# A hybrid encoder layer rewritten as two concurrent instruction chains, FFN and attention

## The chip, the cores and the metric

The kernel runs on the eight cores of one Trainium2 chip, one sequence of the batch per core, with no traffic between cores. The metric is the device time of the slowest core in microseconds. Each core has TensorE (PE, matmul; PEld is its weight load), VectorE (DVE), ScalarE (ACT), GpSimd (POOL) and SyncE (SP), which each work through a list of instructions in order and wait for one another on semaphores. DMAs are started from the SP and POOL lists.

## The reference, cut to what matters

```python
x = LN1(alpha*x + 0.5*SwiGLU_1(x))        # (4096, 1024) per core; D_FF = 2816
P = x @ W_in                              # columns split into heads
o_gla = swish(gg) * RMSNorm(GLA(q, k, v, log_a))       # 4 heads, chunked, a state per head
# DSA, per query t: an indexer picks 256 keys, then softmax attention over them, 8 heads of 64
s     = relu(einsum('bqhd,bsd->bqhs', q_idx, k_idx))   # 8 index heads of 64
score = einsum('bqh,bqhs->bqs', w_idx, s)              # -inf where the key's chunk of 64 lies later
idx   = top_k(score, 256)
o_dsa = softmax(q k[idx]^T / 8) v[idx]
x = LN2(alpha*x + concat(o_gla, o_dsa) @ W_out)
x = LN3(alpha*x + 0.5*SwiGLU_2(x))
```

## The kernel before, in words

The 4096 tokens are cut into eight stages `s` of 512. A stage runs three parts one after the other, on the same tiles: the first FFN, the mixing part, the second FFN. Instructions are recorded by helpers into one list per engine in the order of the program (`Sched.add`, L76), and waits are worked out from the buffers read and written; so the order on each engine is the order in which the code below calls them. Because a helper records each operation, the profile's lines are helper lines: L290 is every matmul, L293 every transpose, L296 and L300 ACT, L302 to L314 DVE (and the POOL additions), L331 the weight DMA.

**FFN** (`ffn`, L403). 22 chunks of gate and up weights: 16 matmuls of 512 columns into two PSUM banks, Silu on ACT into `rh`, one multiplication on DVE into `aT`. Then 12 chunks for the down matrix, 176 matmuls into four banks, eight additions on DVE into the residual `res`. That is 528 matmuls of 512 columns. Then `layer_norm` on four tiles of 128 tokens; the activations are transposed for the next part by `to_xT` as f32. All weights come through one ring of three slots of 512 KB (`ring`, `w_next`), loaded by POOL's DMA from f32 in HBM and cast on the way, in every stage anew.

**Mixing part.** `projection` (L440): 16 chunks of `W_in`. Then for each 128 queries (`t4`; `qb` is their number, 0 to 31, and N = 128(qb+1) keys are admissible): `gla`; `dsa_select`, which scores all keys (per 512 keys and index head one matmul of 512 columns with a zero-padded 128-row operand `qz`, an eviction with Relu to bf16 on ACT or DVE in turn, and a second matmul that sums the heads) and then finds the threshold of the 256th score by bisection on DVE: 32 MAX8, then 12 times a counting pass over N columns and two tiny operations, then a pass that writes a mask of 0 and -30000 into `mb`; `dsa_attend`, which for each 128 keys and four heads adds the mask by a matmul with the identity, two matmuls of 256 columns, an Exp on ACT, and four matmuls of 65 columns with the probabilities as weights; `omix_to_xT`, a transpose. Then `wout`. The loop at L761 calls `gla` and `dsa_select` of the next 128 queries before `dsa_attend` of these. `K`, `V` and the indexer's keys of the whole sequence stay in SBUF.

The eight PSUM banks are shared by all parts. `barrier_bigb` (L435) separates the parts, as `aT`, `qz`, `qbd` and the masks share one buffer, `bigb`.

## Time and profile before

| | |
|---|---|
| median of 3 runs | 6321.32 us (6312.03 to 6363.74) |
| profiled execution, slowest core's span | 6357.3 us, 0.6% above the median |
| spans of the eight cores | 6277.2 to 6357.3 us, mean granted clock 0.797 to 0.809 |
| PE / DVE / ACT / POOL busy | 64% / 46% / 28% / 14% |
| eight mixing parts, 16 FFNs | 3714.8 us, 2635.5 us |

An engine's busy share is an average over parts with different limits, so the rows below split the span into those parts. The boundaries are the DVE memset of L437 (start of a mixing part), the one of L782 (its end) and the output DMA of L787 (end of a stage). TensorE's granted clock is given as a share of 2.4 GHz.

### The profile page before, as it was taken

How to read it: one execution, taken by the hardware profiler on the slowest of the kernel's cores; microseconds unless marked ns; L12 is line 12 of the kernel's file. 1: busy time of each engine (PE TensorE's matmuls, PEld its weight loads, DVE VectorE, ACT ScalarE, POOL GpSimd, SP SyncE). 2: the span in 40 equal slices, each digit the busy share in tenths (PEclk: the TensorE clock that was granted, in tenths of full speed). 3: DMA queues.
4: the chain of work that ended last, by engine and by line, in shares of the span. 5: the costliest groups of instructions: out<-in, count | busy, mean ns of one | idle time of the engine just before them, and what ended most of it. 6: DMA issues, size and time to landing. Idle time of an engine off the chain costs nothing.

```text
span 6357.3 us, 75864 instructions; the slowest of 8 cores (6277.2 to 6357.3 us)
## 1 busy us (share of the span) xinstructions
PE 4094.2 (64%) x23635; PEld 2173.5 (34%) x24032; DVE 2896.6 (46%) x5721; ACT 1804.0 (28%) x3372; POOL 860.8 (14%) x891
## 2 busy tenths in 40 slices
PE   7538753766547764677746776468764657766657
PEld 3323332433333332333424333343332333333443
DVE  2252137223652257422774226862157842267841
ACT  1221132212331133311433113441133531135531
POOL 3201120112002210112101221002220011210001
PEclk9769876887769877888878887789876878877767
DMA  8408840674217730375302763007830027630016
GB/s 133 70 14 133 145 64 7 103 140 72 34 30 135 127 64 1 59 147 93 57 4 51 147 97 57 1 14 133 146 57 7 8 45 148 100 57 1 8 27 109
DMA packets 213589, 452.23 MB, mean 71 GB/s; under 512 B 12880, under 2 KB 12880, under 8 KB 213200
## 3 DMA queue, kind: packets, MB, share of 16 engines
q0 software_dynamic: 193664, 373.34, 37.4%
q1 hardware_dynamic: 19536, 74.01, 3.6%
q8 instruction: 206, 3.38, 0.2%
q14 instruction: 183, 1.50, 0.1%
HBM read 803.82 MB, written 16.78 MB: 129 GB/s over the span
## 4 chain that ended last, share of the span: by engine, by line
PE 38%; DVE 31%; DMA 13%; issue 8%; ACT 7%; DVEq 1%; POOL 1%; ACTq 0%; POOLq 0%; another core or an unknown queue 0%; SPq 0%
PE ps L290 37%; DVE sb_bigb L311 14%; DMA sb_ring<-ws 13%; DVE sb_seg L651 3%; ACT sb_res L296 2%; DVE sb_res L305 2%; DVE sb_small L314 1%; ACT sb_PT L296 1%; PE ps L293 1%; DVE sb_gb L311 1%; ACT sb_acc L296 1%; DVE sb_small L387 1%; DVE sb_gb L309 1%; DVEq L153 1%; DVE sb_small L386 1%
## 5 line engine op out<-in xcount | busy, mean ns | idle before, releaser
L290 PE MATMUL ps<-sb_xT,sb_ring 128*128 128x512 bf16 x6628 | 1561.2, 393 | 378.5 <-DMA sb_ring<-ws 352.4
L331 POOL DMA_DIRECT2D sb_ring<-ws x712 | 509.7, 716 | 4892.6 <-PE ps L290 4558.8
L290 PEld LDWEIGHTS ps<-sb_xT,sb_ring 128*128 128x128 bf16 x6784 | 668.1, 101 | 1267.0 <-issue 594.8
L311 DVE TENSOR_SCALAR_CACHE_REDUCE sb_bigb<-sb_acc,sb_small 128x384 bf16<-128x384 f32 (+29 forms) x360 | 916.6, 2546 | 44.6 <-DVE sb_small L314 1.7
L305 DVE TENSOR_TENSOR sb_bigb<-sb_rh,ps 128x512 bf16<-128x512 f32 x352 | 242.1, 688 | 1240.0 <-PE ps L290 1209.3
L290 PE MATMUL ps<-sb_ring,sb_bigb 128*128 128x512 bf16 x2760 | 630.3, 382 | 51.3 <-DMA sb_ring<-ws 30.5
L296 ACT ACTIVATE sb_PT<-ps 128x512 bf16<-128x512 f32 x1056 | 595.8, 597 | 159.5 <-PE ps L290 146.2
L296 ACT ACTIVATE sb_rh<-ps 128x512 f32<-128x512 f32 (+1 forms) x416 | 233.8, 564 | 1239.7 <-PE ps L290 1208.9
L290 PE MATMUL ps<-sb_gb 128*128 128x512 bf16 (+3 forms) x1131 | 444.2, 402 | 203.5 <-DVE sb_gb L309 188.8
L290 PE MATMUL ps<-sb_Kix,sb_bigb 128*128 128x512 bf16 (+3 forms) x1120 | 452.1, 416 | 89.9 <-ACT sb_rh L300 59.9
L293 PE MATMUL ps<-sb_cf,sb_omix 128*128 128x128 f32 x240 | 45.3, 334 | 719.6 <-DVE sb_omix L305 719.5
L311 DVE TENSOR_SCALAR sb_gb<-ps,sb_wabs 128x512 bf16<-128x512 f32 (+3 forms) x576 | 401.9, 706 | 136.8 <-PE ps L290 99.3
L296 ACT ACTIVATE sb_gb<-ps,sb_wabs 128x512 bf16<-128x512 f32 (+3 forms) x576 | 367.4, 651 | 294.7 <-PE ps L290 239.0
L290 PE MATMUL ps<-sb_bigb,sb_Kc 128*128 128x256 bf16 x2112 | 416.8, 280 | 8.6 <-issue 1.3
L290 PEld LDWEIGHTS ps<-sb_ring,sb_bigb 128*128 128x128 bf16 x2816 | 272.2, 98 | 397.8 <-issue 112.5
L314 DVE SCALAR_TENSOR_TENSOR sb_res<-ps,sb_res 128x512 f32<-128x512 f32 (+1 forms) x256 | 133.9, 554 | 551.5 <-PE ps L290 551.4
L290 PE MATMUL ps<-sb_ring,sb_xT 128*128 128x256 bf16 (+1 forms) x3072 | 342.8, 272 | 53.0 <-DMA sb_ring<-ws 48.2
L293 PE MATMUL ps<-sb_cf,sb_res 128*128 128x128 f32 x544 | 131.2, 423 | 375.4 <-POOL sb_res L305 223.2
L290 PE MATMUL ps<-sb_ident,sb_bigb 128*128 128x512 bf16 x924 | 361.4, 391 | 0.0
L290 PEld LDWEIGHTS ps<-sb_ring,sb_xT 128*128 128x128 bf16 x3072 | 289.0, 100 | 110.0 <-issue 68.5
L290 PE MATMUL ps<-sb_Vc,sb_PT 128*128 128x65 bf16 x4224 | 310.8, 196 | 16.9 <-ACT sb_PT L296 15.0
L305 POOL TENSOR_TENSOR sb_res<-sb_res,sb_gb 128x1024 f32<-128x1024 f32 x96 | 224.5, 2339 | 541.3 <-DVE sb_res L305 541.3
(94 smaller groups left out, 3360.3 us busy)
## 6 DMA issues: line engine op xcount, KB each, us to landing
sb_ring<-ws POOLq DMA_DIRECT2D x712, 512.0 KB, 6.5
sb_gb<-lnp SPq DMA_DIRECT2D x48, 512.0 KB, 5.5
sb_res<-x SPq DMA_DIRECT2D x8, 2048.0 KB, 15.0
out<-sb_res SPq DMA_DIRECT2D x8, 2048.0 KB, 10.7
sb_omix<-x SPq DMA_DIRECT2D x14, 512.0 KB, 8.1
sb_rh<-x SPq DMA_DIRECT2D x14, 512.0 KB, 7.1
sb_cf<-cf SPq DMA_DIRECT2D x1, 592.0 KB, 4.6
```

The lines of the kernel that those rows point to most:

```text
L153: handle.wait_ge(sems[d.eng], d.sigcount)
L290: S.add("pe", lambda e: e.matmul(out, lhsT, rhs, start=start, stop=stop, skip_group_check=skip), reads, writes)
L293: S.add("pe", lambda e: e.transpose(out, in_, identf), list(reads) + [cfB], writes)
L296: S.add("act", lambda e: e.activation(out, in_, func, bias=bias, scale=scale), reads, writes)
L305: S.add(eng, lambda e: e.tensor_tensor(out, in0, in1, op), reads, writes)
L309: S.add(eng, lambda e: e.tensor_scalar(out, in0, s1, None, op0), reads, writes)
L311: S.add(eng, lambda e: e.tensor_scalar(out, in0, s1, s2, op0, op1, accum_out=accum), reads, writes)
L314: S.add("dve", lambda e: e.scalar_tensor_tensor(out, in0, scalar, in1, op0, op1), reads, writes)
L331: S.add("pool", lambda e: e.dma_start(out=ring[:, slot, :], in_=src, max_dma_last_dim=4096), reads=[], writes=[ringB[slot]], dma=ringB[slot])
L386: S.add("dve", lambda e: e.bn_stats(st6[:, 0:6], res[:, t4, 0:512]), [resB[t4]], [sB])
L387: S.add("dve", lambda e: e.bn_stats(st6[:, 6:12], res[:, t4, 512:1024]), [resB[t4]], [sB])
L651: S.add("dve", lambda e, g=g: e.max(seg8[:, g, :], segv[:, g, :]), [accB], [bf("seg%d" % g)])
```

## The change

The kernel is recorded as five streams instead of one order: F (both FFNs), P (projections, GLA, `wout`), S (scoring), B (bisection), T (mask transposes and attention). `Sched.order` keeps the order inside a stream on each engine and merges the streams into one fixed list per engine, by a list scheduling with assumed durations and the priorities `PRIO`. FFN uses PSUM banks 0 to 3 and weight ring `ringF` (3 slots); attention uses banks 4 to 7 and `ringA` (4 slots). While the mixing part of stage `s` runs, the first FFN of stage `s+1` and the second FFN of stage `s-1` are in the F stream. The parts hand their results on through HBM (`x1_d`, `x2_d`, `kv_d`).

- Weights: the first use of a chunk loads and casts f32 from HBM by POOL's DMA and writes the bf16 chunk back to HBM (`wb_d`); later uses load bf16 by SP's DMA.
- Activations come as bf16 from HBM by POOL's DMA (`load_xT`) and are transposed in bf16; `layer_norm` has its power on POOL, one DVE pass, and both the multiplication and the addition on POOL.
- Silu becomes Tanh on ACT and one more DVE operation per chunk (and the factor 0.5 moves into constants).
- Scoring: matmuls with 64 rows, two heads at a time in the two halves of the array's rows (`par`), for 32 queries of four heads each; the head sum has 32 output partitions per matmul. Three of four evictions are on ACT.
- The last pass of the bisection writes 0 or 3e38; PE transposes these masks in bf16, ACT copies them to `maskT`.
- Attention: 256 queries at a time; logits with 64 rows, two heads in the two halves; Exp; then the mask by a DVE minimum (`tt ... ALU.min`) on the exps; then value matmuls and matmuls with ones (for the denominators), each with 64 output partitions and 256 columns. `K` and `V` are loaded per head pair from HBM, 256 KB per 512 keys.
- A reciprocal of 128x256 and a multiplication per head pair and 256 queries; the result lands transposed, so that `omix_to_xT` goes away for it.

The core of the diff (helpers with costs for the planner, layouts of weights and the unchanged bodies left out):

```diff
+PRIO = {
+    "pe": ["T", "P", "S", "B", "F"],
+    "act": ["F", "T", "P", "S", "B"],
+    "dve": ["F", "T", "P", "S", "B"],
+    "pool": ["P", "T", "S", "B", "F"],
+    "sp": ["T", "P", "F", "S", "B"],
+}
...
+    def order(self):
...
+                    st = max(t, free[e])
+                    if e == "act" and op.tab is not None and op.tab != table[0]:
+                        st += 1300.0
+                    key = (st, prio[e].index(k[1]))
+                    if best is None or key < best[0]:
+                        best = (key, k, op, st)
...
+        def issue(self):
...
+            if wbuf.w is None:
+                src = ws_d[c]
+                S.add("pool", lambda e: e.dma_start(out=dst, in_=src, max_dma_last_dim=4096), [], [self.bufs[slot]],
+                      dma=ds("%sp%d" % (self.name, slot)), nbytes=1 << 20)
+                dma("sp", wb_d[c], dst, [self.bufs[slot]], [wbuf], ds("%ss%d" % (self.name, slot)), 1 << 19)
+            else:
+                dma("sp", dst, wb_d[c], [wbuf], [self.bufs[slot]], ds("%s%d" % (self.name, slot)), 1 << 19)
...
+    def load_xT(pre, xb, src_d, srcB, s, xT, bank):
+        for t4 in range(4):
+            row = s * 4 + t4
+            sl = t4 % 2
+            xbuf = bf("%sxb%d" % (pre, sl))
+            dma("pool", xb[:, sl, :], src_d[row * 128:(row + 1) * 128, :], [srcB(row)], [xbuf], ds("%sxb%d" % (pre, sl)), 1 << 19)
+            b = bank()
+            for c in range(8):
+                trb(psb[b][:, c * 128:(c + 1) * 128], xb[:, sl, c * 128:(c + 1) * 128], [xbuf], [PB[b]])
+            cp("dve" if t4 % 2 else "act", xT[:, :, t4 * 128:(t4 + 1) * 128],
+               psb[b].rearrange("p (a t) -> p a t", a=8), [PB[b]], [bf("%sxT%d" % (pre, c)) for c in range(8)])
...
+        rsq(rstd, va, 1, [sB], [sB])
+        ts("dve", z, z, mv[:, 0:1], rstd, ALU.subtract, ALU.mult, [sB, zB], [zB], fast=True)
+        tt("pool", z, z, g, ALU.mult, [zB, gB], [zB])
+        tt("pool", z, z, b, ALU.add, [zB, gB], [zB])
...
-            act(rh[:, sl, :], ps[bg][:], AF.Silu, [PB[bg]], [rhB[sl]])
-            tt("dve", aT[:, fc, :], rh[:, sl, :], ps[bu][:], ALU.mult, [rhB[sl], PB[bu], bigB], [aTB[fc]])
+            act(rhF[:, sl, :], ps[bg][:], AF.Tanh, [PB[bg]], [rB], scale=0.5)
+            stt(rhF[:, sl, :], rhF[:, sl, :], 1.0, ps[bg][:], ALU.add, ALU.mult, [rB, PB[bg]], [rB])
+            tt("dve", aT[:, fc, :], rhF[:, sl, :], ps[bu][:], ALU.mult, [rB, PB[bu]], [aTB[fc]])
...
+        def hsum(kt, ncol, gp, slots):
+            hb = 7
+            for par in range(2):
+                for gi in range(2):
+                    g = gp * 2 + gi
+                    mm(ps[hb][g * 32:(g + 1) * 32, 0:ncol], dg[:, par * 4 + g, :], rel[:, slots[gi * 2 + par], 0:ncol],
+                       par == 0, par == 1, [DB, bf("rel%d" % slots[gi * 2 + par])], [PB[hb]], frac=0.5)
...
+                        mm(ps[bank][:, 0:ncol], qz[rows, t4 * 4 + g, :, :].rearrange("p m c -> p (m c)"),
+                           Kix[rows, kt * 512:kt * 512 + ncol], True, True, [qzB, kb], [PB[bank]], frac=0.5)
...
+                        if n % 4 == 3:
+                            ts("dve", rel[:, rs_, 0:ncol], ps[bank][:, 0:ncol], wa, 0.0, ALU.mult, ALU.max, [PB[bank], wB_], [rB])
+                        else:
+                            act(rel[:, rs_, 0:ncol], ps[bank][:, 0:ncol], AF.Relu, [PB[bank], wB_], [rB], scale=wa)
...
+                for j in range(2):
+                    for par, b in ((0, bX), (1, bY)):
+                        rows = slice(par * 64, (par + 1) * 64)
+                        kc = (u * 2 + j) * 128
+                        mm(ps[b][:, j * 256:(j + 1) * 256], kvs[rows, sl, kc:kc + 128], qd[rows, pr, q0:q0 + 256],
+                           j == 0, j == 1, [kvB[sl], qdB], [PB[b]], frac=0.5)
...
+                    act(p, ps[b][:], AF.Exp, [PB[b]], [pB_], scale=0.125)
+                    tt("dve", p, p, mT, ALU.min, [pB_, mTB], [pB_], fast=True)
...
+                for j in range(2):
+                    for den in range(2):
+                        for par in range(2):
+                            vc = 512 + (u * 2 + j) * 128 + par * 64
+                            lhs = onesb[:] if den else kvs[:, sl, vc:vc + 64]
+                            mm(ps[ob_][par * 64:(par + 1) * 64, den * 256:(den + 1) * 256], lhs,
+                               PT[:, pts[par], j * 256:(j + 1) * 256],
...
+            S.add("dve", lambda e: e.reciprocal(rd[:], ps[ob_][:, 256:512]), [PB[ob_]], [rB], cost=2300)
+            tt("dve", hT[:, 4 + pr, q0:q0 + 256], ps[ob_][:, 0:256], rd[:], ALU.mult, [PB[ob_], rB], [hTB[4 + pr]])
...
+    for k, u in f_units:
+        ffn_unit(k, u)
+    for s in range(NST):
+        for k, u in f_after[s]:
+            ffn_unit(k, u)
+        q = s * 4
+        proj_part1(s)
+        score(q)
+        proj_part2(s)
+        proj_part3(s)
+        gla(s)
+        bisect(q)
+        score(q + 1)
+        bisect(q + 1)
+        score(q + 2)
+        attend(q // 2)
+        score(q + 3)
+        bisect(q + 2)
+        bisect(q + 3)
+        attend(q // 2 + 1)
+        wout(s)
+        ffn_unit(1, s)
```

`f_units` holds the first FFN of stage 0, `f_after[s]` the first FFN of stage `s+1`. In `attend`, a unit is 256 keys and one head pair: half `h` of the queries (256 of them) has h+1 units for each of the four head pairs, 544 in all.

## Rows read from the trace of the kernel before

**Rows 1.** Page, part 1: busy time, share of the span, instructions.

```profile
PE 4094.2 (64%) x23635; PEld 2173.5 (34%) x24032; DVE 2896.6 (46%) x5721; ACT 1804.0 (28%) x3372; POOL 860.8 (14%) x891
```

**Rows 2.** Windows, eight mixing parts: length, busy time (instructions) per engine, clock, DMA.

```profile
core 6: us, PE busy (x) PEld busy (x) DVE busy (x) ACT busy (x) POOL busy (x), PEclk, DMA share, GB/s
194.00:482.50 288.50, 144.80 (x879) 91.09 (x888) 120.33 (x392) 70.04 (x160) 38.42 (x36) 0.70 0.27 42
...
5534.20:6181.70 647.50, 399.64 (x2862) 239.13 (x2908) 443.13 (x681) 287.39 (x525) 38.44 (x36) 0.72 0.11 20
sum 3714.80, PE 2116.13 PEld 1291.41 DVE 2336.40 ACT 1414.99 POOL 307.36; mean PE 264.52 PEld 161.43 DVE 292.05 ACT 176.87 POOL 38.42
```

**Rows 3.** Windows, the 16 FFNs, same columns: first, one amid, last, sum.

```profile
0.00:194.00 194.00, 131.31 (x569) 61.52 (x580) 56.13 (x63) 26.35 (x43) 61.47 (x50) 0.88 0.74 114
...
4313.70:4468.70 155.00, 124.92 (x564) 56.54 (x576) 35.82 (x61) 26.55 (x42) 32.23 (x37) 0.92 0.78 134
...
6181.70:6350.30 168.60, 136.81 (x517) 56.84 (x528) 32.33 (x56) 22.28 (x36) 31.48 (x35) 0.78 0.65 106
sum 2635.50, PE 1978.11 PEld 882.13 DVE 560.20 ACT 389.01 POOL 553.43; mean PE 123.63 PEld 55.13 DVE 35.01 ACT 24.31 POOL 34.59
```

**Rows 4.** Page, part 4: the chain that ended last, by engine.

```profile
PE 38%; DVE 31%; DMA 13%; issue 8%; ACT 7%; DVEq 1%; POOL 1%; ACTq 0%; POOLq 0%; another core or an unknown queue 0%; SPq 0%
```

**Rows 5.** Chain in order of time, two FFN pieces: start us, us, count.

```profile
4350.16 10.74 PE ps L290 x49
...
6196.90 13.04 PE ps L290 x49
```

**Rows 6.** Waits, whole span: who waited for whom, us, times, longest.

```profile
PE ps L290 <- DMA sb_ring<-ws: 431.2, 174, 35.8
```

**Rows 7.** Timeline of PE, first FFN's end and the first projection after it.

```profile
164.12 1.89 PE L290 MATMUL ps<-sb_ring,sb_bigb 128*128 128x512 bf16 x8 [0.44 <-DMA sb_ring<-ws]
...
197.74 2.37 PE L290 MATMUL ps<-sb_xT,sb_ring 128*128 128x512 bf16 x7
```

**Rows 8.** Groups by form, POOL: count, then busy us, mean ns, idle before.

```profile
L305 POOL TENSOR_TENSOR sb_res<-sb_res,sb_gb 128x1024 f32<-128x1024 f32 x96 | 224.5, 2339 | 541.3 <-DVE sb_res L305 541.3
```

**Rows 9.** DMA issues: count, KB each, median us to landing.

```profile
sb_ring<-ws POOLq DMA_DIRECT2D x712, 512.0 KB, 6.5
...
sb_omix<-x SPq DMA_DIRECT2D x14, 512.0 KB, 8.1
```

**Rows 10.** Groups by form, PE: the value matmuls.

```profile
L290 PE MATMUL ps<-sb_Vc,sb_PT 128*128 128x65 bf16 x4224 | 310.8, 196 | 16.9 <-ACT sb_PT L296 15.0
```

**Rows 11.** Timeline of DVE, the bisection of the last 128 queries.

```profile
6012.16 9.05 DVE L651 MAX8 sb_seg<-sb_acc 128x8 f32<-128x128 f32 x32
...
6023.70 4.48 DVE L311 TENSOR_SCALAR_CACHE_REDUCE sb_bigb<-sb_acc,sb_small 128x4096 bf16<-128x4096 f32 x1
...
6028.89 4.48 DVE L311 TENSOR_SCALAR_CACHE_REDUCE sb_bigb<-sb_acc,sb_small 128x4096 bf16<-128x4096 f32 x1
...
6086.26 2.35 DVE L311 TENSOR_SCALAR sb_bigb<-sb_acc,sb_small 128x4096 bf16<-128x4096 f32 x1
```

**Rows 12.** Groups by form, DVE.

```profile
L311 DVE TENSOR_SCALAR sb_gb<-ps,sb_wabs 128x512 bf16<-128x512 f32 x480 | 357.5, 750 | 119.1 <-PE ps L290 83.7 <-DVE sb_gb L311 8.6 <-issue 0.4
L305 DVE TENSOR_TENSOR sb_bigb<-sb_rh,ps 128x512 bf16<-128x512 f32 x352 | 242.1, 688 | 1240.0 <-PE ps L290 1209.3 <-ACT sb_rh L296 30.7
...
L305 DVE TENSOR_TENSOR sb_omix<-ps,sb_small 128x256 f32<-128x256 f32 x64 | 27.2, 425 | 7.2 <-DVE sb_small L712 1.2
...
L305 DVE TENSOR_TENSOR sb_rh<-sb_rh 128x512 f32<-128x512 f32 x32 | 22.2, 692 | 34.0 <-ACT sb_rh L300 34.0
...
L311 DVE TENSOR_SCALAR sb_bigb<-sb_acc,sb_small 128x512 bf16<-128x512 f32 x1 | 0.5, 486 | 0.1
```

**Rows 13.** Groups by form, ACT.

```profile
L296 ACT ACTIVATE sb_PT<-ps 128x512 bf16<-128x512 f32 x1056 | 595.8, 597 | 159.5 <-PE ps L290 146.2 <-ACT sb_PT L296 4.7
...
L296 ACT ACTIVATE sb_gb<-ps,sb_wabs 128x512 bf16<-128x512 f32 x480 | 324.5, 686 | 264.5 <-PE ps L290 216.7 <-DVE sb_wabs L314 47.5 <-issue 0.2
```

More of the change, by code:

```diff
@@ L20 @@
 ALPHA = 2.0 ** 0.25
-C_FFN = 0.5 / ALPHA
+C_FFN = 0.25 / ALPHA
 C_MIX = 1.0 / ALPHA
@@ L279, in build @@
-    KcB = [bf("Kc%d" % i) for i in range(NST)]
-    VcB = [bf("Vc%d" % i) for i in range(NST)]
-    KixB = [bf("Kix%d" % i) for i in range(NST)]
-    bank_rr = [0]
-    def next_bank(pool=(0, 1, 2, 3, 4, 5, 6, 7)):
-        bank_rr[0] += 1
-        return pool[bank_rr[0] % len(pool)]
-    def mm(out, lhsT, rhs, start, stop, reads, writes, skip=False):
-        S.add("pe", lambda e: e.matmul(out, lhsT, rhs, start=start, stop=stop, skip_group_check=skip), reads, writes)
-    def tr(out, in_, reads, writes):
-        S.add("pe", lambda e: e.transpose(out, in_, identf), list(reads) + [cfB], writes)
+    DS = {}
@@ new lines, in ds, with bankF, bankA, mm @@
+    def ds(name):
+        if name not in DS:
+            DS[name] = DSem(name)
+        return DS[name]
+    cfB = bf("cf")
+    cB = bf("consts")
+    acc_B = [bf("acc0"), bf("acc1")]
+    mTB = bf("maskT")
+    rr = {"F": 0, "A": 0, "S": 0}
+    def bankF():
+        rr["F"] += 1
+        return rr["F"] % 4
+    def bankA():
+        rr["A"] += 1
+        return 4 + rr["A"] % 4
+    def mm(out, lhsT, rhs, start, stop, reads, writes, frac=1.0, f32=False, skip=False):
+        c = max(fsz(rhs), 48) / 2.3 * frac * (4.0 if f32 else 1.0)
+        S.add("pe", lambda e: e.matmul(out, lhsT, rhs, start=start, stop=stop, skip_group_check=skip), reads, writes, cost=c)
@@ new lines, in build @@
+    rF = Ring("rF", ringF, RF, seqF)
+    seqA = []
+    for s in range(NST):
+        seqA += list(range(CH_P, CH_P + 17)) + list(range(CH_WO, CH_WO + 4))
+    rA = Ring("rA", ringA, RA, seqA)
+    dma("sp", cf[:], cf_d, [], [cfB], ds("cf"), 624640)
+    cp("dve", identb[:], identf, [cfB], [cB])
+    cp("dve", m32b[:], m32, [cfB], [cB])
+    ts("dve", gn, gn, 0.5, None, ALU.mult, None, [cfB], [cfB])
+    S.add("pool", lambda e: e.memset(onesb[:], 1.0), [], [cB])
+    S.add("pool", lambda e: e.memset(nhalf[:], -0.5), [], [cB])
@@ L481, in fm_chunk, with proj_part2 @@
+    def proj_part2(s):
+        S.stream = "P"
+        e1, e2, e2t = bf("E1"), bf("E2"), bf("E2tok")
+        mB = mTB
+        S.add("pool", lambda e: e.memset(qgbd, 0.0), [], [mB], cost=2000.0)
+        for name in ("gq", "gk"):
+            w, wB = rA.next()
+            wv = w.rearrange("p (c f) -> p c f", c=8)
+            for p in range(2):
+                bank = bankA()
+                fm_mm(wv, p, bank, wB)
+                pv = ps[bank]
+                if name == "gq":
                     for hh in range(2):
@@ L624, in hsum @@
[L624 to L637 removed]
+        S.stream = "S"
@@ L795, in build @@
+    S.stream = "F"
+    S.add("sp", lambda e: e.nop(), reads=[], writes=resB)
     S.emit(nc, es)
     es.close()
+    nc_span["us"] = S.span / 1000.0
+    nc_span["S"] = S
     return nc
+nc_span = {}
 def _chunk_cols(w, cols_list):
```

1119 lines of the change are left out of this document (611 added, 508 removed).

## The prediction

> **What bounds the kernel now.** I read the busy shares first [rows 1]: no engine fills the span, so some time is lost to order. The windows by part tell where. In the eight mixing parts, 3715 us, DVE is busy for 2336 and PE for 2116 [rows 2]: each waits for the other, as scoring (PE, ACT, DVE) and bisection (DVE alone) alternate. In the 16 FFNs, 2636 us, PE is busy for 1978 while DVE works for 560 and ACT for 389 [rows 3]. The chain that ended last says the same: PE 38%, DVE 31%, DMA 13% [rows 4]; the DMA share is weights, for which PE waits 431 us [rows 6]. So the parts want different engines and run one after the other: there is something to overlap.
>
> TensorE has two paces in the FFNs: 49 matmuls in 10.74 us (219 ns) in a stage amid, 49 in 13.04 us (266 ns) in the last [rows 5], with a granted clock of 0.92 and 0.78 over those windows [rows 3]: mostly the 2.4 GHz level, and less. The Trainium skill, TensorE: Matmul & The Clock Gate, Part 1, says that three cores of a die with dense matmuls bring the whole die to 13/16 of the clock; the 266 ns agree with that, the 219 ns of the stages amid, where all cores also do FFN, don't. By the page every FFN would run at the slower pace, as in rival two.
>
> **F stream, per unit.** I take 0.24 us per matmul of 512 columns, between the two paces. 528 of them: 127 us (116 to 140). Between two FFNs lies a turnaround. Before, from the end of the last matmul (166.0) to the first projection (197.7) it is 31.7 us [rows 7], with one POOL pass of 2.34 us per tile [rows 8]. Now two POOL passes per tile for four tiles make 18.7 us; behind them, on the same POOL stream, stand the DMAs that fetch the next activations, four through two buffers, so two rounds at 6.5 to 8.1 us [rows 9], 13 to 16; statistics, transposes and copies add about 10. I take 45 (from 25, if one round hides, to 57, the old 31.7 plus 9.4 of POOL and 16 of loads). A unit is 172 us, two are 344 per stage. The weight waits go: a chunk is needed every 16 x 0.24 = 3.8 us, and two of the three slots are in flight over a landing of 6.5 to 8.1. SP's list, nearly empty before, now holds both rings, K and V; a blocked head there could give back anything from 0 to the 431 us. I take 0, as the planner puts loads early, and keep the other end for the range.
>
> **Attention's work on PE, per stage.** Let C be the stage's score columns for its four query blocks, 1280 + 2048s.
> - Projections and output: unchanged, 320 matmuls, 77 us. Transposes (now bf16) and GLA: I allow 25.
> - Scoring: as before 16 column passes per key, 16C/512 matmuls, but in halves of the array. Attention: before, per 128 keys and query block, 2048 columns of mask and logits and eight value matmuls that take 196 ns in the record [rows 10]; now per unit twelve matmuls of 256 columns (6 of 512), 4(4s+3) units.
> - No row shows matmuls on half the array: every one before is 128*128. So a gain g between 1 (no pair runs together) and 2. In the middle, 1.5, scoring is 6.4 + 10.2s and attention 11.5 + 15.4s; over all stages 337 + 523 = 860 us (645 at 2, 1290 at 1).
>
> The Trainium skill, TensorEngine Tiling (Array Packing), Theoretical Speedup, gives up to 2 for halves; its Key Properties say that a change of tiling mode drains the array, and here FFN matmuls stand between the pairs. No run shows the price; by the first rule alone the sum falls by the 215 us between 860 and 645, the second speaks against it.
>
> Together 120 + 25.6s. I let none of it fit into the turnarounds (part of it may: rival one), since the planned order is fixed while durations move. PE then needs per stage 292 (s=0, one FFN unit), 490, 515, 541, 566, 592, 618, and 471 (s=7, one unit).
>
> **DVE, per stage.** A bisection takes 76.5 us at N = 4096, from the MAX8 to the end of the mask pass, with 5.19 us per counting step [rows 11]; most of it goes with N (1.09 ns x 12 per column, the mask pass 0.57, MAX8 1.7), so 14 us + 15.4 per 1000 columns. Nothing of this is changed. A stage: 56 + 15.4C/1000. Other items:
> - Scoring keeps one eviction in four, two per 512 columns at 750 ns [rows 12]: 2.9C/1000.
> - Mask minimum, new: two per unit on 512 bf16 columns in SBUF. Bounds: 692 ns for the same width in f32 with two sources, 486 for one source to bf16 [rows 12]; I take 0.49, nearest in type: 3.9(4s+3), 533 us in all (1088 of them; 753 at 692 ns).
> - FFN: two passes of 688 ns per chunk instead of one [rows 12], 22 x 1.38 = 30, and 18 for sums and norms: 48 per unit.
> - Reciprocal of 128x256: nearest row 425 ns for a pass of that size from PSUM [rows 12]; 7 us with the multiplications (22 if the reciprocal took five times the row, which would be 15 us a stage). Projections and GLA: 50.
>
> DVE: 148 + 53.2s, plus 48 per unit; 568 at s=7, 3442 over all, against 2897 before [rows 1]. More work, on an engine that becomes the bound of the late stages.
>
> **The attention chain, per stage.** Its own order: loading, gates and index queries, 55 us (two load rounds, then projections in turn with ACT); the first scoring, now set by ACT with six Relus of 686 ns and a copy near 597 per 512 columns [rows 13], 2.9 + 4.7s; then DVE's work except the second half's minima (7.8(s+1)) and the 50 of projections and GLA, which fall in the earlier time; then attention of the second half, two Exps of 597 ns [rows 13] and a gap, 1.35 us per unit, 10.8(s+1); output projection 20. Sum: 179 + 60.9s + 48 per FFN unit, with FFN's DVE work inside as it goes ahead in the priorities. That is 227, 336, 397, 458, 519, 580, 640 and 653. ACT's own work, some 360 us at s=7, and POOL's additions are inside these times.
>
> **Sum.** A stage takes the larger of both: 292 + 490 + 515 + 541 + 566 + 592 + 640 + 653 = 4289. At the start the first FFN runs alone, 194 us now [rows 3], and also writes its weights back: 202. At the end the last FFN runs alone: 15 of loads, 127, and 25 of norms and store, 167 (168.6 now, [rows 3]). Total 4658 against the profiled span of 6357.3, which is 0.6% above the median of the runs; taken off as well: 4630 us.
>
> **Rivals.**
> 1. Everything fits: 219 ns, pairs at 2, turnarounds of 30 us and a quarter of attention's PE work inside them, and the chain 60 us shorter as small DVE work falls into its gaps. Stages: PE 369 + 13s against the chain; 223 + 382 + 395 + 408 + 459 + 520 + 580 + 593, and 346 at the ends: 3906 us. For it: PE idles in 43% of the mixing parts [rows 2]. Against: both chains must hit a fixed order.
> 2. The pairs give nothing (each matmul on half the array takes its own time, or the drains eat the gain), and the slow pace holds, 266 ns. PE per stage 512 + 42.5s: 327 + 554 + 597 + 639 + 682 + 724 + 767, 653 for the last, and 395 at the ends: 5338. With one of the two, about 5000. For it: the last FFN [rows 5], and no row that shows a pair. Against: the stages amid.
> 3. Slower: the chains don't overlap. Each engine has one fixed list. Where its head waits for something that comes later than planned (PE's for a minimum that stands behind a counting pass of up to 4.48 us on DVE, [rows 11]), everything behind it on that engine waits, the other chain too, and delays it in turn. Without any overlap: 16 units of 172 us, 2752, plus the mixing parts as they are, 3715, plus the 533 of minima: 7000. It decides from the point at which less than about 640 of the 2752 us are hidden. Against: FFN has four banks of its own, so its matmuls can go on for two chunks, 7.7 us, without DVE, longer than one pass.
>
> **How the numbers follow.** The forecast 0.57 (4400 to 4950), rival one 0.16, rival two 0.20 with 5000 to 5340, rival three 0.05; 0.02 for a partly failed overlap that lands within 1%. About 1% is what a measurement of this kernel can tell from no change. The range, 4100 to 5350, leaves out the best corner of rival one, and rival three; SP's 431 us and the minima at 692 ns (220 us of DVE) lie within it. Faster by over 1%: 0.57 + 0.16 + 0.20 = 0.93, same 0.02, slower 0.05.
>
> **What would show it.** In the profile after: waits of PE for the weight ring near nothing; FFN matmuls with a spacing of 219 to 266 ns; two 64-row matmuls that start close together (g near 2) or 216 ns apart per 512 columns (g = 1); the minimum near 0.49 us; DVE busy near 3440 us, about three quarters of the span, and idle least in late stages; PE's gaps before an FFN near 45 us, partly filled by attention. Stages should grow from some 490 to 650 us. Wrong would be: stages of equal length above 650 (PE order, rival three), DVE below 60% in stage 7, or PE waiting for SP's loads.

## The result and the profile after

The changed kernel takes 5688.38 us (median of 4 runs, 5606.17 to 5797.23) beside 6325.71 for the kernel before. In a part of the runs one die shows a lower clock and takes longer, so the ratio, 0.889 with a 95% interval of 0.884 to 0.894, is that of the runs without it, and a span below is that of the slowest core of the dies without it in the profiled execution. The kernel is faster by 11%, as forecast in sign, but even its fastest run is 256 us above the upper end of the range, 5350. The span is 5604.4 us after, against 4658 in the prediction's sum: 946 us are to be explained.

The page of the kernel after, parts 1 and 4 (busy time, share, instructions; the chain that ended last, by engine):

```profile
PE 4032.8 (72%) x23152; PEld 1800.0 (32%) x23152; DVE 3255.7 (58%) x6299; ACT 1730.5 (31%) x3001; POOL 714.9 (13%) x569
...
PE 50%; DVE 20%; issue 11%; DMA 8%; ACT 5%; POOL 4%; DVEq 1%; SPq 0%; POOLq 0%; ACTq 0%
```

Against [rows 1] and [rows 4], PE's share has risen and the DMA share has fallen. DVE's busy time is 3256 us where the prediction had 3442. PE's is 4033 where its terms make 3709 (16 times 127 for the FFNs, 8 times 120 and 28 times 25.6 for attention). Neither has so much more to do that it would explain 946 us: DVE was idle for 2349 us of the span, PE for 1572.

A stage is measured here from one memset of `qgbd` to the next. POOL reaches this memset when it has issued the stage's last activation load. Windows of stages 1, 6 and 7 (the last up to the end of its attention): length, busy time of PE, PEld, DVE, ACT, POOL (instructions), granted clock, DMA share, GB/s:

```profile
641.10:1228.70 587.60, 418.13 (x2190) 192.53 (x2190) 286.87 (x708) 122.22 (x217) 101.99 (x89) 0.83 0.55 145
...
3806.20:4623.00 816.80, 576.72 (x3574) 249.19 (x3574) 529.05 (x909) 308.75 (x531) 80.91 (x60) 0.84 0.32 100
4623.00:5400.00 777.00, 511.57 (x3230) 218.89 (x3230) 513.58 (x852) 325.14 (x564) 37.61 (x27) 0.75 0.21 65
```

| stage | 0 | 1 | 2 | 3 | 4 | 5 | 6 | before the first memset and after the last |
|---|---|---|---|---|---|---|---|---|
| predicted | 292 | 490 | 515 | 541 | 566 | 592 | 640 | 1022 (202 + 653 + 167) |
| after | 352 | 588 | 555 | 603 | 677 | 743 | 817 | 1271 |
| e1_order | 354 | 592 | 552 | 587 | 646 | 693 | 762 | 1187 |
| e15_drain_priced (the last version) | 370 | 392 | 450 | 543 | 598 | 669 | 740 | 1167 |

In stage 6 neither engine is full: PE 577 and DVE 529 of 817 us. The boundary ahead of this stage, then the stage cut at its steps, same columns:

```profile
3740.00:3806.00 66.00, 16.29 (x86) 8.27 (x84) 15.58 (x28) 3.07 (x3) 25.21 (x20) 0.63 0.46 134
...
3806.20:3899.00 92.80, 87.28 (x447) 35.20 (x448) 32.24 (x62) 46.22 (x78) 1.93 (x2) 0.93 0.32 98
3899.00:4016.00 117.00, 106.23 (x639) 60.05 (x637) 99.43 (x170) 24.68 (x48) 9.15 (x8) 0.96 0.43 139
4016.00:4062.00 46.00, 45.76 (x216) 13.36 (x215) 14.13 (x26) 32.27 (x54) 0.20 (x1) 1.00 0.24 81
4062.00:4140.50 78.50, 5.73 (x37) 3.33 (x35) 74.47 (x110) 2.05 (x2) 23.11 (x16) 0.54 0.30 94
4140.50:4190.00 49.50, 47.19 (x214) 14.46 (x214) 16.41 (x25) 34.78 (x56) 0.00 (x0) 0.84 0.13 42
4190.00:4312.00 122.00, 122.00 (x878) 50.57 (x879) 90.40 (x196) 66.89 (x123) 0.00 (x0) 1.00 0.42 126
4312.00:4382.00 70.00, 68.82 (x347) 24.78 (x344) 54.17 (x65) 31.34 (x50) 0.00 (x0) 1.00 0.32 106
4382.00:4462.50 80.50, 0.33 (x6) 0.16 (x3) 75.91 (x111) 2.99 (x4) 21.10 (x13) 0.52 0.11 39
4462.50:4545.00 82.50, 71.58 (x700) 36.87 (x700) 52.53 (x119) 64.46 (x116) 0.00 (x0) 0.89 0.28 78
4545.00:4623.00 78.00, 21.78 (x104) 10.40 (x104) 19.36 (x32) 3.07 (x3) 25.40 (x20) 0.66 0.45 140
```

In the boundary (3740, and the last row for the next one) no engine is busy for more than 25 of 66 us. The stage then starts with projections and the first scoring (3806); the first bisection runs beside the linear attention and FFN matmuls (3899). From there the steps stand one behind the other. The scoring of block q+1 has PE and ACT (4016), then its bisection has DVE alone, with PE at 6 of 78 us (4062). The scoring of q+2 leaves DVE at 16 of 50 (4140). The first attention half (4190) and the scoring of q+3 (4312) fill PE, beside the third bisection. The bisection of q+3 again has DVE alone, with PE at 0.3 of 80 (4382), and the second attention half follows (4462). It is the alternation of the kernel before [rows 2], inside the attention chain, and the FFN has nothing left to fill it with: the next second FFN needs this stage's result.

The waits say the same (engine, line, what it waited for: total us, times, longest):

```profile
PE ps L417 <- DVE sb_mb L446: 453.2, 16, 82.0
...
PE ps L417 <- DMA sb_xbF<-x: 290.9, 36, 50.5
...
DVE sb_zt L449 <- DMA sb_zt<-x: 233.4, 25, 13.5
...
PE ps L417 <- DMA sb_xbA<-x: 213.1, 27, 38.6
```

PE stands at the head of a mask transpose (L417) until the bisection's mask pass (L446) is done.

### The profile page after: what moved, and what is told of

The parts are those of the page before. It is cut to its first block, busy times and chain, and to the rows that moved or that the text cites. A ratio compares the mean times of both kernels' runs of the same rounds, so it can differ in the third digit from the quotient of the medians.

```text
span 5604.4 us, 77186 instructions; the slowest of 8 cores (5576.5 to 5604.4 us)
## 1 busy us (share of the span) xinstructions
PE 4032.8 (72%) x23152; PEld 1800.0 (32%) x23152; DVE 3255.7 (58%) x6299; ACT 1730.5 (31%) x3001; POOL 714.9 (13%) x569
## 4 chain that ended last, share of the span: by engine, by line
PE 50%; DVE 20%; issue 11%; DMA 8%; ACT 5%; POOL 4%; DVEq 1%; SPq 0%; POOLq 0%; ACTq 0%
PE ps L414 49%; DVE sb_mb L446 7%; ACT sb_PT L421 2%; DMA sb_zt<-x 2%; POOL sb_zt L436 2%; DVE sb_PT L436 2%; DMA sb_ringF<-ws 2%; DMA wb<-sb_ringF 1%; POOL sb_res L436 1%; PE ps L417 1%; DMA sb_xbF<-x 1%; DVE sb_seg L891 1%; DVE sb_small L449 1%; DMA sb_xbA<-x 1%; ACT sb_rel L421 1%
## 5 line engine op out<-in xcount | busy, mean ns | idle before, releaser
L414 PE MATMUL ps<-sb_xTF,sb_ringF 128*128 128x512 bf16 x5632 | 1395.0, 393 | 53.4 <-DMA sb_ringF<-ws 28.2
L446 DVE TENSOR_SCALAR_CACHE_REDUCE sb_mb<-sb_acc,sb_small 128x384 bf16<-128x384 f32 (+29 forms) x360 | 916.2, 2545 | 38.0 <-DVE sb_small L444 1.0
L414 PEld LDWEIGHTS ps<-sb_xTF,sb_ringF 128*128 128x128 bf16 x5632 | 525.1, 100 | 730.2 <-issue 219.7
L414 PE MATMUL ps<-sb_ringF,sb_aT 128*128 128x512 bf16 x2816 | 694.4, 389 | 50.0 <-DVE sb_res L449 29.3
L421 ACT ACTIVATE sb_rel<-ps,sb_small 128x512 bf16<-128x512 f32 (+3 forms) x864 | 525.3, 651 | 227.9 <-PE ps L414 223.6
L436 DVE TENSOR_TENSOR sb_PT<-sb_PT,sb_maskT 128x512 bf16<-128x512 bf16 x1088 | 473.8, 458 | 197.3 <-ACT sb_PT L421 180.9
L446 DVE TENSOR_SCALAR sb_rel<-ps,sb_small 128x512 bf16<-128x512 f32 (+3 forms) x288 | 202.7, 704 | 434.2 <-PE ps L414 433.7
L414 PE MATMUL ps<-sb_PT,sb_kvs 128*64 128x256 bf16 x2176 | 376.7, 313 | 107.7 <-DVE sb_PT L436 72.3
L414 PE MATMUL ps<-sb_ringA,sb_hT 128*128 128x256 bf16 (+2 forms) x2560 | 352.7, 295 | 120.6 <-DVE sb_zt L449 82.7
L414 PE MATMUL ps<-sb_Kix,sb_qz 64*128 64x512 bf16 (+3 forms) x1152 | 358.2, 422 | 59.1 <-ACT sb_rel L421 39.5
L417 PE MATMUL ps<-sb_identb,sb_mb 128*128 128x128 bf16 x528 | 49.6, 262 | 483.3 <-DVE sb_mb L446 453.2
L414 PE MATMUL ps<-sb_PT,sb_onesb 128*64 128x256 bf16 x2176 | 339.8, 308 | 0.0
```

The lines of the kernel that those rows point to most:

```text
L414: S.add("pe", lambda e: e.matmul(out, lhsT, rhs, start=start, stop=stop, skip_group_check=skip), reads, writes, cost=c)
L417: S.add("pe", lambda e: e.transpose(out, in_, identb[:]), list(reads) + [cB], writes, cost=80.0)
L421: S.add("act", lambda e: e.activation(out, in_, func, bias=bias, scale=scale), reads, writes, cost=170.0 + 0.833 * fsz(out), tab=tab)
L436: S.add(eng, lambda e: e.tensor_tensor(out, in0, in1, op), reads, writes, cost=c)
L446: S.add(eng, lambda e: e.tensor_scalar(out, in0, s1, s2, op0, op1, accum_out=accum), reads, writes, cost=c)
```

## The experiments

My main theory (1): dependencies on PSUM banks 4 to 7 are taken in the order in which the program records its steps. The scoring of q+1 is recorded behind the mask transposes of q, which wait for the whole bisection of q. So scoring, bisection and attention go one behind the other. Rival theories: (2) PE's own time, with a drain at each change of tile shape and pairs that the planner split; (3) hand-overs between units and stages; (4) DVE's amount of work.

**e1_order: the recorded order of the attention chain.**

```diff
+        score(q + 1)
         gla(s)
         bisect(q)
-        score(q + 1)
+        score(q + 2)
         bisect(q + 1)
-        score(q + 2)
+        score(q + 3)
         attend(q // 2)
-        score(q + 3)
         bisect(q + 2)
```

> Nothing is left out; only the order in which the program records its steps changes: the scoring of block q+1 is recorded ahead of the linear attention, those of q+2 and q+3 ahead of the bisection of the block before and ahead of the first attention half. Theory 1 (dependencies on PSUM banks 4 to 7 follow the recorded order, so the scorings of q+1, q+2 and q+3 wait for whole bisections and attention halves, and scoring, bisection and attention stand one behind the other): the late stages lose 40 to 60 us for each scoring that now runs beside vector work, stage 6 falls from 817 us to 660 to 730, the span from 5604 to 5100 to 5350. Theory 2 (PE's own time, with a drain of 0.1 us at each of 2997 changes of tile shape and pairs split up by the planner, sets the stages): no gain, the new order has 3102 changes, so 5560 to 5650. Theory 3 (turnarounds and reloads between stages): within 1%.

Measured: span 5371.8 us, 233 less; its ratio to the kernel before is 0.849 (0.840 to 0.858). Stage 6 is 762 us. Its stretch with the first bisection, and PE's wait for the mask pass:

```profile
3800.00:3905.00 105.00, 101.42 (x573) 49.44 (x570) 88.34 (x134) 47.27 (x83) 5.08 (x4) 1.00 0.40 126
```

```profile
PE ps L417 <- DVE sb_mb L446: 177.8, 7, 65.6
```

PE (projections, the scoring of q+1) and DVE (the bisection of q) are now busy together, and the wait fell from 453 to 178 us. Theory 1 holds in kind, as the others expected no gain here, but it expected more: the span missed its 5100 to 5350, and stage 6 its 660 to 730. Stages 5 and 6 lose 50 and 55 us, stage 1 nothing. That the shared buffer at fault is the PSUM banks is read from the code; no run tested it apart from the order.

**e2_pairs: each pair, head sum, logit and value unit in one piece for the planner.**

```diff
-                mm(ps[b][:, j * 256:(j + 1) * 256], kvs[rows, sl, kc:kc + 128], ...)
+                ms.append((ps[b][:, j * 256:(j + 1) * 256], kvs[rows, sl, kc:kc + 128], ...))
+            mmg(ms, [kvB[sl], qdB], [PB[bX], PB[bY]])
```

> Nothing is left out; the two 64-row halves of a scoring product, the four products of a head sum, the four of a logit unit and the eight of a value unit are each handed to the planner as one piece, so that no FFN matmul falls between them. Changes of tile shape fall from 2997 to 2396. Theory 2 (split pairs and drains set the time): 601 drains at 0.1 us are 60 us, some 290 scoring pairs that run together again are 290 x 0.2 = 60 us, so 5604 falls by about 120 us, to 5450 to 5520, with the gain in early and late stages alike. Theory 1 (the attention chain's serial order sets the late stages, PE has idle time there): 0 to 60 us, of which most in stages 0 to 3; the late stages stay within 1.5%.

Measured: 5547.5 us, 57 less: at the top of theory 1's 0 to 60 and half of theory 2's 120. But stages 4, 5 and 6 lose 11, 14 and 20 us and stages 0 and 1 nothing, where theory 1 had put the gain into the early stages. What it mends is seen on PE in the kernel after (start us, length as recorded, instructions merged):

```profile
4314.94 0.39 PE L414 MATMUL ps<-sb_Kix,sb_qz 64*128 64x512 bf16 x1
4315.25 0.39 PE L414 MATMUL ps<-sb_xTF,sb_ringF 128*128 128x512 bf16 x1
4315.57 0.39 PE L414 MATMUL ps<-sb_Kix,sb_qz 64*128 64x512 bf16 x1
4315.90 0.39 PE L414 MATMUL ps<-sb_xTF,sb_ringF 128*128 128x512 bf16 x1
```

An FFN matmul stands between the halves of a pair, and starts are 0.31 to 0.33 us apart instead of 0.216. In the trace of the kernel after, 249 of 576 scoring pairs run together (starts under 30 ns apart), here all 576.

**e3_no_ffn and e4_no_attention: one chain alone.** 

```diff
# e3_no_ffn
-        for fc in range(NFC):
...
-        for dh in range(2):
...
# e4_no_attention
-        proj_part1(s)
...
-        wout(s)
```

> All products of the two FFNs are left out, with their activations (an FFN unit only loads, transposes, normalises and stores), so the attention chain runs nearly alone. Theory 1: the chain by itself takes nearly as long as the late stages took with the FFN: stage 6 at least 720 of 817 us, stage 7 at least 680 of 777, the whole kernel 4500 to 5000 us. Theory 2 (PE is the bound, by drains and split pairs): without the FFN's 2000 us of PE the stages collapse, stage 6 to 500 to 620 us, the kernel to 3300 to 4000. The prediction's chain term (179 + 60.9 s + 48 per unit) would make stage 6 without its two units 544 us.

> The whole attention chain is left out (the second FFN reads the first one's result), so 16 FFN units run alone, one after the other. At the pace of 0.216 us that the matmuls show beside the attention, a unit's 528 matmuls take 114 us; what is above that is the turnaround. The prediction priced a unit at 127 + 45 = 172 us, 2750 in all. Theory 3 (the turnaround at the end of a unit is what the stages wait for): 200 us or more per unit, 3200 and above. Theories 1 and 2: 150 to 175 us per unit, 2400 to 2800.

Measured: the attention chain alone takes 4678.0 us, with stage 6 at 752.6 of 817. The chain sets the late stages. PE's granted clock differs, though:

```profile
core 4: 4678.0 us, clock 0.647
```

With less for PE to do, the mean granted clock was 0.647, against 0.827 on core 4 of the kernel after. The steps did not take longer for it. The scoring of q+1 in stage 6, with the same 48 instructions on ACT, in the kernel after and in e3:

```profile
4020.00:4059.00 39.00, 38.76 (x183) 10.64 (x181) 12.09 (x18) 28.66 (x48) 0.00 (x0) 1.00 0.21 68
...
3301.00:3341.00 40.00, 32.73 (x110) 5.92 (x108) 9.97 (x15) 27.74 (x48) 0.00 (x0) 0.50 0.00 1
```

The minima of the second attention half, from the first to the last, took 74.9 us in the kernel after and 73.7 in e3. So stage 6 without the FFN is close to what the chain takes by itself.

The 16 FFN units alone take 2839.8 us, between the 2400 to 2800 of theories 1 and 2 and theory 3's 3200. One unit and the gap behind it:

```profile
256.90:375.50 118.60, 117.28 (x528) 51.88 (x528) 33.16 (x49) 13.14 (x22) 1.42 (x2) 0.98 0.45 142
375.50:426.50 51.00, 4.10 (x33) 3.10 (x32) 13.33 (x26) 2.05 (x2) 23.66 (x17) 0.52 0.59 161
```

170 us, of the 172 that the prediction had. Theory 3 falls for the FFN's own turnaround as the main cause. Two units take more, those that use a chunk of weights for the first time, load it as f32 and write it back:

```profile
0.00:256.90 256.90, 141.19 (x593) 60.57 (x594) 48.52 (x79) 18.52 (x27) 50.17 (x62) 0.84 0.81 185
426.50:653.60 227.10, 137.05 (x560) 57.20 (x561) 46.46 (x74) 15.19 (x24) 44.78 (x47) 0.82 0.79 182
```

They took 257 and 227 us, where the sum had 202 and 172.

**e5_ffn1_ahead** (on top of e1_order):

```diff
-    lead = 1
+    lead = 8
```

It came from stage 1, which e1_order left at 592 us. In the kernel after, the last norm passes of stage 1's output projection on POOL, PE's next matmuls, and a window between them:

```profile
1088.10 4.86 POOL L436 TENSOR_TENSOR sb_zt<-sb_zt,sb_maskT 128x1024 f32<-128x1024 f32 x2 [1.06 <-DVE sb_zt L446]
...
1173.45 18.50 PE L414 MATMUL ps<-sb_ringF,sb_aT 128*128 128x512 bf16 x85 [0.22 <-DVE sb_res L449]
1215.03 1.01 PE L417 MATMUL ps<-sb_identb,sb_xbA 128*128 128x128 bf16 x8 [23.08 <-DMA sb_xbA<-x]
...
1093.00:1215.00 122.00, 92.37 (x416) 40.57 (x414) 35.32 (x58) 8.96 (x15) 15.21 (x10) 0.89 0.45 149
```

The output projection of stage 1 was done at 1093; stage 2 has its first activations at 1215, when the first FFN of its tokens has ended. For these 122 us the attention chain had nothing to do, while PE was busy for 92 of them, with that FFN. That unit had stood behind a second FFN (648 to 1000), which itself had waited for stage 0.

> Nothing is left out. The new recorded order of e1_order, and all eight first FFNs stand ahead of the second ones in the FFN chain (lead 8 instead of 1), so that no attention stage waits for a first FFN that is queued behind a second one, and second FFNs may slip into the late stages, where TensorE idles. Theory 1, with a hand-over between the chains as a second cause: stages 1 to 3, which took 592, 552 and 587 us in e1_order against 418, 473 and 522 of the attention chain alone, lose 50 to 120 us each, the late ones gain little, and 5380 falls to 5100 to 5250. Theory 2 (PE's own work sets stages 1 to 3): the work only moves, 5330 to 5430.

Measured: 5233.2 us, 139 less than e1_order. Stages 1 and 2 fall to 454 and 514, stage 5 grows from 693 to 727: some of the work moved, most of the gain stayed. This lies in theory 1's range, 5100 to 5250.

**e6_mask_store** (e1_order, and the fourth bisection writes into `rel` instead of `mb`):

```diff
+        if qb % 4 == 3:
+            mv, mvB = rel[:, :, :].rearrange("p a c -> p (a c)"), [bf("rel%d" % i) for i in range(8)]
```

> Nothing is left out. The new recorded order of e1_order, and the fourth bisection of a stage keeps its mask and the output of its counting passes in the store of the Relu results, free at that time, instead of the store that the third one's mask holds until the first attention half has ended. Theory 1 (the bisection of block q+3 stands exposed, some 75 us in stage 6 with PE idle, for that store alone): 50 to 75 us less in each of stages 5 to 7, 20 to 50 in 2 to 4, so 5380 falls to 5080 to 5230. If DVE's amount of work is the limit (theory 4), the bisection only moves and the attention half beside it grows as much: 5330 to 5400.

Measured: 5363.2 us against 5371.8, nothing: in theory 4's range. The stretches of the first attention half and behind it, and what DVE did in the first:

```profile
4100.00:4230.00 130.00, 129.56 (x902) 53.43 (x900) 99.98 (x196) 64.07 (x118) 0.00 (x0) 1.00 0.42 128
4235.00:4310.00 75.00, 25.86 (x131) 11.62 (x129) 71.43 (x85) 3.56 (x4) 15.97 (x11) 0.69 0.20 68
```

```profile
L436 DVE TENSOR_TENSOR sb_PT<-sb_PT,sb_maskT 128x512 bf16<-128x512 bf16 x101 | 39.8, 419 | 13.5 <-ACT sb_PT L421 12.9
L446 DVE TENSOR_SCALAR_CACHE_REDUCE sb_mb<-sb_acc,sb_small 128x3456 bf16<-128x3456 f32 x7 | 26.7, 3809 | 0.5
```

My reason was wrong. The store was free, but the third bisection got only 7 counting passes in 130 us, between minima and FFN passes, and ended with the attention half. The fourth, which comes behind it on DVE, still stood alone for 75 us. DVE was busy for 100 of the 130 us and PE for all of them. So it was not DVE's amount of work, as in theory 4, that held the third bisection back, but its place in DVE's list, the last of the priorities. That is read from these rows; of the edits, only the priority in e10_norm_on_dve below bears on it.

**e7_three** (e5, the mask store, and two activation loads of the next stage ahead of the norms of `wout` on POOL) and **e8_three_pairs** (e7 with the pieces of e2_pairs):

```diff
+        if s + 1 < NST:
+            for t4 in range(2):
+                fetch("A", xbA, x1_d, lambda r: bf("x1_%d" % r), s + 1, t4)
         load_gb(gbA, mTB, 1, ds("gbA"))
```

> Nothing is left out. The order of e1_order, the first FFNs ahead, the second mask store, and the first two activation loads of the next stage ahead of the norms of the output projection on the POOL queue. Theory 1: the gains add up, 130 to 280 of the FFN order, 150 to 300 of the mask store, and 15 to 25 us at each of seven stage boundaries (100 to 170): 4700 to 5000. If PE's own time with its drains is next (theory 2): about 5000 to 5100, with PE above 80% of the span. If DVE's is (theory 4): DVE above 75%.

> Nothing is left out. As e7_three, and the half-array products handed to the planner as whole pieces, as in e2_pairs. Theory 2: now that the attention chain no longer waits, PE's own time counts, and 600 to 650 fewer changes of tile shape and the pairs that run together again give 100 us and more over e7_three. Theory 1: the same 57 us as between the first profiles or less, within 1% of e7_three.

Measured: 5161.8 us for e7, 71 less than e5, of which the mask store had given nothing alone. That is above what any theory expected, with PE at 78% and DVE at 63% of the span. e8: 5078.8, another 83 less, between the two expectations. With fewer waits in the chain the pairs count for more than the 57 us of e2_pairs: theory 2 gains weight as theory 1's waits go.

**e9_half_steps**, on the changed kernel:

```diff
-KIT = 12
+KIT = 6
```

> The changed kernel with 6 counting steps in each bisection instead of 12: half of the steps are left out, so thresholds are coarser and other keys are kept; nothing else changes. At 5.19 us per step for 4096 columns this takes about 15 us off a mean block and 30 x 15 = 450 to 480 us off DVE. Theory 1 (bisections stand exposed one behind the other in the attention chain): 300 to 420 us of it come off the span, to 5180 to 5300, above all in stages 4 to 7. Theory 2 (PE's time): under 80 us. Theory 4 (DVE's amount sets the late stages) expects what theory 1 does; the two differ in e6_mask_store and here only in whether DVE idles in the late stages.

Measured: 5235.9 us, some 368 less than the changed kernel, in the range of theories 1 and 4. DVE's busy time fell by 505 us, from 3256 to 2750, somewhat more than the 450 to 480 expected. So nearly three quarters of what the counting took stood on the path that sets the end. DVE idles for 47% of the span, which speaks for theory 1.

**e10_norm_on_dve** (e8 with the attention's norm passes on DVE, and FFN last in DVE's priorities) and **e14_norm_only** (without the priorities). The boundary on POOL in the kernel after:

```profile
3743.96 4.82 POOL L436 TENSOR_TENSOR sb_zt<-sb_zt,sb_maskT 128x1024 f32<-128x1024 f32 x2 [1.13 <-DVE sb_zt L446]
3752.38 0.62 POOL L453 DMA_DIRECT2D sb_xbF<-x  x1 [3.59 <-DMA x<-sb_zt]
3757.09 0.56 POOL L536 TENSOR_TENSOR sb_small<-sb_small,sb_nhalf 128x1 f32<-128x1 f32 x1 [4.10 <-DVE sb_small L444]
3758.71 4.83 POOL L436 TENSOR_TENSOR sb_zt<-sb_zt,sb_maskT 128x1024 f32<-128x1024 f32 x2 [1.06 <-DVE sb_zt L446]
```

A tile takes 14.8 us from norm to norm (3743.96 to 3758.71); POOL's two passes are a third of it, and its list also holds a load for the next FFN, which waits for the tile's store.

```diff
-        tt("pool", z, z, g, ALU.mult, [zB, gB], [zB])
+        e = "dve" if tag[0] == "A" else "pool"
+        tt(e, z, z, g, ALU.mult, [zB, gB], [zB])
```

> Nothing is left out. As e8_three_pairs, with the two passes of the attention's norm (by gain and bias) on DVE, idle at that time, instead of POOL, where a pass takes 2.35 us and the FFN's norms stand on the same engine; and on DVE the FFN comes last in the priorities instead of first. Theory 3 (hand-overs between stages are exposed): 8 to 12 us for each of eight stages and somewhat more where the FFN's norms collided, 5079 falls to 4950 to 5010. Theory 2 (PE and its drains): within 1%, 5030 to 5100.

> Nothing is left out. As e8_three_pairs, with the attention's norm on DVE, and the priorities on DVE as they were: e10_norm_on_dve without its second edit. Theory 3 (hand-overs): the norm alone gives the gain, 4960 to 5020 us. If the priority gave it, 5050 to 5080.

Measured: 4958.9 us for e10 and 4996.4 for e14. The norm alone gives 82 us over e8, as theory 3 expected. The priority, FFN behind the bisection on DVE, gives some 35 more: such spans of four runs of e10 lie at 4955 to 4959, of four runs of e14 at 4987 to 4996, though on two chips. e15_drain_priced below goes without this priority.

**e11_chain_alone** (e8 without the FFN's products):

> As e8_three_pairs, with all products and activations of the two FFNs left out (their units only load, transpose, normalise and store): the bound that the mended attention chain sets by itself. In the unmended order it took 4678 us so. If the chain is what sets the time of e8_three_pairs too, 4250 to 4500, with stage 6 at least 600 of 731 us; if the sharing of PE, DVE and ACT with the FFN sets it (theory 2), under 4000 and stage 6 under 560.

Measured: 4322.5 us, stage 6 at 649 of 731 us, at a granted clock of 0.658: as with the chain as the bound. What the lower clock did to the steps was not taken apart here.

**e12_half_between and e13_full_between** (e4_no_attention with 704 small products between FFN matmuls, on 64 rows or on all 128):

```diff
+                if c == 3:
+                    mm(ps[4][:, 0:64], identb[0:64, :], xTF[0:64, 0, 0:64], True, True, [cB, bf("FxT0")], [PB[4]])
```

> As e4_no_attention (attention left out), with a product of 64 rows and 64 columns on half the array, into a bank that nothing reads, put between the fourth and the fifth matmul of each accumulation of the first FFN part: 704 of them, 1408 changes of tile shape. By the price read from start to start in the changed kernel, 0.1 us for a change, that is 141 us and 20 us for the products themselves: each FFN unit's matmuls go from 118 to 128 us, the kernel from 2840 to about 3000. If a change costs nothing, 119 us per unit and 2860.

> As e4_no_attention (attention left out), with the same 704 products of 64 columns as in e12_half_between, but on all 128 rows, so that the tile shape never changes. e12_half_between took 2981 us by its slowest core, 141 more than without them. If the changes of shape cost that, and not the products, this one takes 20 us more than without them, 2850 to 2870, and a change costs (2981 - 2860)/1408 = 0.086 us; if the products themselves do, 2960 to 2990.

Measured: 2980.9 and 2848.8 us. On PE in e12, then in e13:

```profile
1060.74 0.20 PE L414 MATMUL ps<-sb_xTF,sb_identb 64*128 64x64 bf16 x1
1060.87 1.90 PE L414 MATMUL ps<-sb_xTF,sb_ringF 128*128 128x512 bf16 x8
1062.70 0.20 PE L414 MATMUL ps<-sb_xTF,sb_identb 64*128 64x64 bf16 x1
```

```profile
1000.33 0.19 PE L414 MATMUL ps<-sb_xTF,sb_identb 128*128 128x64 bf16 x1
1000.36 1.89 PE L414 MATMUL ps<-sb_xTF,sb_ringF 128*128 128x512 bf16 x8
1002.08 0.19 PE L414 MATMUL ps<-sb_xTF,sb_identb 128*128 128x64 bf16 x1
```

From one small product to the next lie 1.96 us (8 matmuls of the FFN) with two changes of tile shape, and 1.75 without. By the spans a change costs (2980.9 - 2848.8) / 1408 = 0.094 us, by these starts 0.105. The kernel after has 2997 changes of tile shape. At 0.094 they would be 281 us of PE time, by an estimate: only changes between 128*128 and 64*128 were priced, and those are 1289 of the 2997. The prediction had no term for them but its gain of 1.5 instead of 2.

**e15_drain_priced** (e14, planned with 0.1 us for a change of tile shape and the measured durations of minimum and reciprocal):

```diff
+                if e == "pe":
+                    if op.mode != pmode[0]:
+                        st += 100.0
+                    pmode[0] = op.mode
```

> Nothing is left out. As e14_norm_only, and the planner's model charges PE 0.1 us at each change of tile shape and takes the measured 458 ns for the minimum (346 before) and 1757 ns for the reciprocal; the work itself is the same, only the order planned from it changes. If what remains above the prediction is mostly the planned order not matching the chip, 4850 to 4940; if it is the drains and the shared engines themselves, no gain: within 1% of e14_norm_only.

Measured: 4927.7 us, 69 less than e14, for the same work in another planned order: in the first expectation's range. The order has 2586 changes, more than the 2553 of e14, so the gain does not come from fewer of them; which of the two edits gave it was not told apart. It is the fastest version, with 4924.06 us as its best run against 5606.17 of the changed kernel, 12% less.

## Why the prediction was wrong

The failed step is "The attention chain, per stage": "the first scoring", "then DVE's work". It put one scoring on the path and let DVE work through the rest of the stage without a gap. That needs the other three scorings to run beside bisections, and the recorded order forbids it for two of them. The terms for DVE were good (529 us of stage 6, predicted 563). The time in which DVE idles was not: 288 of 817 us, where the sum left 77 of 640. By the rows of stage 6:

| DVE idle in stage 6, us | in the sum | measured |
|---|---|---|
| loading, gates, first scoring | 36 | 61 |
| from the first bisection to the fourth | 0 | 139 |
| second attention half | 21 | 30 |
| output projection to the next stage | 20 | 59 |

Of the 139 us, 65 lie in the scorings of q+1 and q+2, which stand alone, and 47 in the first attention half and the scoring of q+3, where PE is busy for 191 of 192 us. e1_order, which changes the order alone, took 55 us off this stage and 233 off the span. So the order of scoring and bisection is shown as the cause of a quarter of the 946 us; further steps of the sum that failed, the hand-overs and the output projection above all, hold the other parts that were found.

The edits, each on top of the one before, as far as they go (us of span):

| | span | less by |
|---|---|---|
| changed kernel | 5604 | |
| recorded order of scoring and bisection | 5372 | 233 |
| first FFNs ahead | 5233 | 139 |
| mask store and loads ahead of the norms | 5162 | 71 |
| pairs in one piece | 5079 | 83 |
| norm on DVE | 4996 | 82 |
| planned with drains and measured durations | 4928 | 69 |
| predicted | 4658 | 270 open |

The shares depend on the sequence: the pairs gave 57 us alone and 83 late, the mask store 9 us alone. The last version, which does nearly the same work, lies inside the forecast's 4400 to 4950.

Point by point:

- **Weights hidden: right,** but for the first use. PE's 431 us [rows 6] are 77 now over both rings (waits of 41, 25, 6 and 5 us), of which the 41 fall into the first unit.
- **FFN unit: right,** 118.6 + 51 = 170 us alone, predicted 127 + 45, except for first uses of weights (257 and 227 us alone): "202" for the first FFN was too little, and the first memset of `qgbd` came at 289.5 us. With all eight cores at work, 6997 of 7479 starts from one FFN matmul to the next in the kernel after are 0.21 to 0.23 us (the 2.4 GHz level) and 314 are 0.43 (1.2 GHz); 8 are near rival two's 266 ns.
- **"A stage takes the larger of both": wrong in stage 1.** The chains depend on each other. The larger of both needs each chain to have work at all times; here the attention chain stood for 122 us, until a first FFN that was queued behind a second one had ended.
- **"Output projection 20": wrong by a factor of three.** The boundary took 66 us ahead of stage 6 (3740 to 3806); from the last value matmuls of attention (3728) to the last norm pass (3794) it is 66 us as well. I had counted matmuls, not what they wait for: four tiles in two buffers with a load, a norm on POOL and a store each. The wait of 233 us for `sb_zt` shows it.
- **PE's pairs: half right.** Pairs that stand together do run together (g near 2), but 327 of 576 scoring pairs were split, and changes of shape cost 0.094 us. The price of the gain was misread too: at 2 the sum falls by some 100 us and not by 215, as the chain sets stages 6 and 7 and soon stage 5. The Trainium skill, TensorEngine Tiling (Array Packing), Key Properties, says that a change of mode drains the array; the runs agree, with 0.094 us as the price.
- **DVE's rows:** the minimum at 458 ns against 490 was right; the reciprocal was off by four, near the upper bound that I had named and not taken (the planner's own cost in the diff was 2300 ns):

```profile
L436 DVE TENSOR_TENSOR sb_PT<-sb_PT,sb_maskT 128x512 bf16<-128x512 bf16 x1088 | 473.8, 458 | 197.3 <-ACT sb_PT L421 180.9 <-issue 0.2
...
L988 DVE RECIPROCAL sb_rd<-ps 128x256 f32<-128x256 f32 x64 | 112.4, 1757 | 59.0 <-PE ps L414 58.7
```

- **Range:** its upper end took bad prices for single operations (pairs at 1, the slow pace). The error came from the order, which entered only as rival three, chains with almost no overlap. A case between, in which each chain overlaps the other but not itself, was missing. None of the three signs of being wrong came: stages grow from 352 to 817 us, DVE is busy for 66% of stage 7, and PE waits 30 us for weights that SP loads. The sign that did tell was DVE at 58% of the span instead of three quarters.

What stays open: the last 270 us. In e15_drain_priced 177 of them lie in stages 5 and 6, 145 ahead of the first memset and behind the last, 112 in stages 0, 3 and 4, while stages 1 and 2 are 163 shorter than predicted. The 2586 changes of tile shape that are left would be 243 us of PE time at 0.094, but how much of that lies on the path was not told apart from the sharing of DVE between the chains.

## What to carry to other kernels

When steps are merged by a planner, write down which buffers two steps share and in which order the program records them, before letting one hide under the other: a bank used by both is a wait, whatever the planner does. Take the maximum over two chains only after looking for hand-overs between them, and count a stage boundary by its loads, stores and buffers, not by its matmuls. Keep products of one tile shape together, and give the planner measured durations. Look at where an engine that should be the bound idles, step by step, and not only at its amount of work.

## What was not expected of the hardware

- A change of tile shape on PE, between 128 and 64 rows, cost 0.094 us by e12 and e13; a pair's halves in the two halves of the array start 3 to 4 ns apart.
- The reciprocal of 128x256 f32 from PSUM took 1757 ns, against 425 for another pass of that size [rows 12].
- With the FFN's products left out, the mean granted clock was 0.647 and 0.658 where it had been 0.827 and 0.851, and yet a scoring took 40 us at 0.50 and 39 at 1.00. With the FFN alone it was 0.98 during its matmuls.
